# The readout weight transfers of the scan rounds, issued by SyncE instead of ScalarE

## The chip, the cores and the metric

The kernel runs on one core of a Trainium2 chip. A core has five engines with instruction streams of their own: TensorE (PE, with its weight loads shown apart as PEld), VectorE (DVE), ScalarE (ACT), GpSimd (POOL) and SyncE (SP). They work at the same time and wait for each other by semaphores. SP computes nothing in this kernel: it issues transfers. ACT issues some between its computations, POOL a few. An engine's stream is worked off in order, so whatever stands behind a wait or an issue waits too. The metric is the device time of one execution in microseconds (us).

## What is computed

A backbone of two layers on 256 context and 256 latent tokens of width 1024. In each layer a normalised and modulated input is projected for three branches that mix tokens (a bidirectional state-space scan, grouped-query attention, neighbourhood attention), these are merged, and a mixture of 16 experts follows. The change touches the readout of the scan:

```python
def s5_bidirectional(u_ctx, u_lat, lam_re, lam_im, log_dt, b_re, b_im, c_re, c_im, d_skip, need_ctx):
...
    def scan_direction(seq, d):
        lam = lax.complex(lam_re[d].astype(f32), lam_im[d].astype(f32))
        dt = jnp.exp(log_dt[d].astype(f32))[:, None]
        lam_bar = jnp.exp(lam * dt)
        b_bar = ((lam_bar - 1.0) / lam)[..., None] * lax.complex(b_re[d].astype(f32), b_im[d].astype(f32))
...
        _, states = lax.associative_scan(_recurrence_combine, (a, bu), axis=1)
        return states

    def readout(states, d):
        cm = lax.complex(c_re[d].astype(f32), c_im[d].astype(f32))
        y = jnp.einsum('blgp,ghp->blgh', states, cm).real
...
    y_lat = (readout(st_f[:, n_ctx:], 0) + readout(st_b[:, :n_lat], 1)
             + dsk * u_lat.astype(f32)).astype(u_lat.dtype)
```

There are 32 groups of 16 channels with a state of 64, and two directions.

## The kernel before, in words

All weights lie packed in HBM as slots of 128 x 2048 numbers (1 MB). SP loads them into a ring of six slots (`ring`, one semaphore `slot_in` per slot) in the order in which PE will read them. Whenever PE is done with slots, the matmul that begins the next piece of work raises `slot_used` (table `RELEASE`), and SP, which waits for that count, issues the load of the weights six places on. Before the change this is a loop on SP (lines 529 to 533): six waits and six loads in its body, and the remainder written out behind it. In a round of the scan PE reads one to four slots.

The scan works in chunks of 8 tokens (`STEP`). Its readout runs in eight rounds a layer, q = 0 to 7 (`NQ`), each for four of the 32 groups, and a ninth pass only closes the last one. The weights that carry what the tokens of a chunk give each other form a block Toeplitz matrix: one strip of 15 blocks of 16 columns holds all of it, and each of its 8 block rows is a window of 128 columns of that strip, moved by 16. In round q:

- PE multiplies coefficients `cp` with `bb` into two PSUM banks (the z matmuls, 32 of them). POOL has formed `cp` (lines 1965 to 1973, six operations of 128 x 640); it may begin the block of round q + 1 when PE is done with `y` and `yb` of round q - 1. In rounds 6 and 7 VectorE forms half of it (lines 1524 to 1526).
- ACT copies one half of z into the strip `zs` (line 1089, 16 x 512), and VectorE the other half (line 1501) and adds the skip term (lines 1503, 1505); VectorE raises `zd_done` twice. Both must first see `tm_in`: all eight transfers of the round before have landed.
- ACT waits for `zd_done` (line 1246) and, from round 2 on, for the `y` matmuls of two rounds before, which read the buffer that is to be overwritten, and then issues eight transfers (lines 1249 to 1251), one for each block row: 16 partitions x 4 x 128 numbers, 32 KB, from `zs` to `tm[:, q % 2]`, SBUF to SBUF. Each raises `tm_in` by 16.
- In round q + 1, after its z matmuls, PE waits for `tm_in` of round q (line 842) and does the `y` and `yb` matmuls (48 in all). The profile shows the z and y matmuls of a round as one run of 80.

The rest of a round is other work, woven in so that PE has something to do: a piece of the modulation (`mr`, two ring slots, whose row ACT copies out into `mrow`, line 1089, and which PE then turns into columns, `mc`), a projection of the layer (`qn`, `kn`), and in rounds 0 to 4 the normalisation and rotation of the queries and keys of one block: PE forms the mean square (`qk_ms`), ACT the square root into `rstd` (line 1099), VectorE the reciprocal (line 1804) and the product (line 1805), and PE the rotation matmul (`rope`), which stands last in the round, right before the z matmuls of the next. In layer 0 rounds 5 to 8 do a piece of the next layer's modulation instead: there PE waits between `mr` and `mc` for ACT's copy. Layer 1 has no such piece, and its projections of queries are 256 tokens wide, those of layer 0 512.

On ACT the order of a round is: copy into `zs`, wait, eight issues, (rounds 5 to 8 of layer 0: copy of the row of the next layer's modulation), square root, square of the next block, copies of projections, copy of the modulation row. All these orders are written by hand.

## Time and profile before

| | |
|---|---|
| median of 3 runs | 1886.58 us (1876.59 to 1891.76) |
| the profiled execution | 1883.41 us |
| span of its trace, first to last instruction | 1881.7 us |
| PE / DVE / ACT / POOL busy | 91% / 37% / 22% / 16% of the span |
| transfers of line 1251 | 128, of 32 KB |
| loads into the ring | 176, of 1 MB |

The busy shares count computing instructions; waiting and issuing transfers don't count. The rounds lie at about 178 to 326 us in layer 0 and at about 1248 to 1377 us in layer 1. In the timelines an instruction's idle time before it stands in brackets with the instruction that ended it; in the chain of waits "ACTq" and "SPq" mean the sequencer of the engine, as when it issues a transfer.

### The profile page before, as it was taken

To read this page: it belongs to the slowest core of one execution; us is meant where nothing else is said; L and a number is where in the kernel's file an instruction comes from. 1 tells how busy PE (TensorE), PEld (TensorE's weight loads), DVE (VectorE), ACT (ScalarE), POOL (GpSimd) and SP (SyncE) were. 2 spreads that over 40 slices of the span, in tenths; PEclk is the share of its full clock that TensorE was granted. 3 is DMA by queue.
4 is the path that set the end of the run, shared out by engine and by line. 5 is a ranking of instruction groups with operands and counts; after the bars stand their busy time and mean duration, and the time that the engine had idled before them with its cause. 6 is when DMAs were issued, how large, how long until landed. Compare 5 with 4: busy or idle time off the path is not lost.

```text
span 1881.7 us, 29185 instructions
## 1 busy us (share of the span) xinstructions
PE 1707.3 (91%) x11470; PEld 1033.7 (55%) x11470; DVE 703.5 (37%) x1564; ACT 417.6 (22%) x866; POOL 302.2 (16%) x263
## 2 busy tenths in 40 slices
PE   5999988989999999899988988998889999995697
PEld 2467555554444444455555546776557888453354
DVE  3578653660110112411101168696654111421123
ACT  4011211552000001322222251111044000331133
POOL 0004340880000000200000120035355000000000
PEclk9999998899999999999999989999689999998899
DMA  9311258409312152599999523124571436899991
GB/s 391 121 46 69 91 215 318 93 1 358 134 67 112 67 212 118 195 368 360 388 396 391 209 108 112 63 84 168 197 139 46 157 137 265 332 390 411 411 362 62
DMA packets 108138, 384.06 MB, mean 204 GB/s; under 512 B 42016, under 2 KB 61472, under 8 KB 68864
## 3 DMA queue, kind: packets, MB, share of 16 engines
q1 hardware_dynamic: 55920, 327.04, 44.6%
q10 hardware_dynamic: 47840, 24.82, 5.7%
q0 software_dynamic: 4272, 30.67, 4.7%
q8 instruction: 81, 1.33, 0.3%
q14 instruction: 25, 0.20, 0.0%
HBM read 363.09 MB, written 31.98 MB: 210 GB/s over the span
## 4 chain that ended last, share of the span: by engine, by line
PE 60%; DVE 13%; DMA 9%; SPq 6%; issue 3%; POOL 3%; ACT 3%; ACTq 3%; POOLq 0%; DVEq 0%
PE tile_ps L575 53%; SPq L520 6%; DMA arena<-sorted_in 3%; PE turn_ps L575 3%; POOL arena L1983 3%; ACTq L1251 2%; DMA vn<-in_wpack 2%; PE out_ps L575 1%; DMA ring<-in_wpack 1%; PE turn_ps L896 1%; DVE rstd L1804 1%; DVE arena L1846 1%; DMA x<-in_xT 1%; DVE arena L1538 1%; DMA arena<-in_rpb 1%
## 5 line engine op out<-in xcount | busy, mean ns | idle before, releaser
L575 PE MATMUL tile_ps<-h,ring 128*128 128x512 f32 (+1 forms) x1312 | 476.7, 518 | 8.1 <-ACT h L1106 5.0
L575 PEld LDWEIGHTS tile_ps<-h,ring 128*128 128x128 f32 x1312 | 252.6, 194 | 216.1 <-issue 200.5
L575 PE MATMUL tile_ps<-arena 128*32 128x256 f32 (+5 forms) x3152 | 278.7, 357 | 18.9 <-ACT arena L1347 4.9
L575 PE MATMUL tile_ps<-arena,ring 128*128 128x512 f32 (+1 forms) x704 | 235.3, 486 | 2.7 <-issue 2.7
L575 PEld LDWEIGHTS tile_ps<-arena 128*32 128x32 f32 (+4 forms) x3152 | 187.0, 145 | 80.2 <-issue 47.2
L575 PEld LDWEIGHTS tile_ps<-arena,ring 128*128 128x128 f32 x704 | 133.6, 190 | 96.6 <-issue 87.6
L1983 POOL TENSOR_SCALAR arena<-arena,smx 128x512 f32<-128x512 f32 (+1 forms) x96 | 129.0, 1362 | 75.1 <-DVE smx L1834 74.8
L575 PE MATMUL tile_ps<-ring,arena 128*32 128x256 f32 (+2 forms) x1008 | 95.0, 424 | 18.3 <-DMA ring<-in_wpack 13.6
L1320 ACT ACTIVATE arena<-tile_ps 128x512 f32<-128x512 f32 (+1 forms) x56 | 27.5, 491 | 347.4 <-PE tile_ps L575 347.3
L1867 DVE TENSOR_TENSOR arena<-tile_ps,arena 128x512 f32<-128x512 f32 (+1 forms) x32 | 17.9, 558 | 212.1 <-PE tile_ps L575 212.1
L1965 POOL TENSOR_TENSOR arena<-arena 128x640 f32<-128x640 f32 x16 | 22.0, 1374 | 363.9 <-PE tile_ps L575 363.8
L575 PEld LDWEIGHTS tile_ps<-ring,arena 128*32 128x32 f32 (+1 forms) x1008 | 49.5, 124 | 53.9 <-issue 36.5
L1685 DVE TENSOR_TENSOR arena<-tile_ps,arena 64x256 f32<-64x256 f32 x24 | 10.0, 417 | 175.5 <-ACT arena L1185 175.5
L1945 POOL TENSOR_SCALAR h<-h,amuls,mods 128x256 f32<-128x256 f32 x12 | 12.1, 1015 | 393.1 <-DVE h L1559 353.8
L575 PE MATMUL tile_ps<-qn,arena 128*64 128x256 f32 (+1 forms) x272 | 64.7, 393 | 11.1 <-DMA vn<-in_wpack 11.1
L575 PE MATMUL tile_ps<-ring,h 128*128 128x256 f32 (+1 forms) x384 | 72.4, 351 | 0.0
L1282 ACT ACTIVATE arena<-tile_ps,smx 128x512 f32<-128x512 f32 (+1 forms) x96 | 58.7, 616 | 56.3 <-DVE smx L1828 54.1
L575 PEld LDWEIGHTS tile_ps<-ring,h 128*128 128x128 f32 x384 | 64.4, 194 | 7.1
L896 PE MATMUL turn_ps<-con,arena 128*128 128x128 f32 x320 | 53.4, 294 | 16.1 <-DVE arena L1838 8.6
L575 PE MATMUL tile_ps<-qa,arena 128*64 128x256 f32 (+1 forms) x272 | 64.7, 393 | 0.0
L1828 DVE TENSOR_REDUCE smx<-tile_ps 128x1 f32<-128x512 f32 (+1 forms) x96 | 54.6, 599 | 26.0 <-PE tile_ps L575 24.8
L896 PEld LDWEIGHTS turn_ps<-con,arena 128*128 128x128 f32 x320 | 35.0, 145 | 51.7 <-issue 23.3
(316 smaller groups left out, 2278.0 us busy)
## 6 DMA issues: line engine op xcount, KB each, us to landing
ring<-in_wpack SPq DMA_DIRECT2D x176, 1024.0 KB, 7.4
arena<-in_wpack SPq DMA_DIRECT2D x64, 1024.0 KB, 16.2
h<-in_wpack SPq DMA_DIRECT2D x15, 1024.0 KB, 25.4
qa<-in_wpack SPq DMA_DIRECT2D x12, 1024.0 KB, 9.4
qn<-in_wpack SPq DMA_DIRECT2D x12, 1024.0 KB, 12.6
kn<-in_wpack SPq DMA_DIRECT2D x12, 1024.0 KB, 14.7
vn<-in_wpack SPq DMA_DIRECT2D x12, 1024.0 KB, 16.8
sorted_out<-arena ACTq DMA_DIRECT2D x44, 128.0 KB, 7.6
```

Source lines behind the costliest of these rows:

```text
L520: sp.dma_start(dst, src).then_inc(arrived, 16)
L575: return nc.tensor.matmul(out, lhsT, rhs, start=start, stop=stop)
L896: ins = nc.tensor.transpose(turn_ps[:, half, t * P:(t + 1) * P], probs[:, N % (LAG + 1), half, t * P:(t + 1) * P], c("ident"))
L1251: act.dma_start(tm[j * GRP:(j + 1) * GRP, q % 2], zs[:, :, a:a + P]).then_inc(tm_in, 16)
L1282: A(probs[:, N % (LAG + 1), half, 0:nk], bank((l, "sc", n, half))[:, 0:nk], ACT.Exp, bias=smx[:, 0, at:at + 1], accum_out=smx[:, 1, at:at ...
L1320: free(job, A(sig[:, n % 2, c0:], bank(job)[:, c0:], ACT.Sigmoid))
L1538: ins = TT(tmp[k], spread(came, 1, STEP), spread(pwb[:, k, 0:STEP, gs], 3, NB - 1), ALU.mult)
L1804: link(dve.reciprocal(qrs[:, t:], qrs[:, t:]))
L1828: dve.tensor_reduce(smx[:, 0, at:at + 1], bank(job)[:, 0:nk], AX.X, ALU.max, negate=True).then_inc(max_done, 1)
L1846: link(TT(b, b, spread(c("far_cols"), 1, 2 * GRID_H), ALU.add))
L1965: link(TT(o0, pv[0], cv[0], ALU.mult))
L1983: pool.tensor_scalar(v, v, smx[:, 2, at:at + 1], None, ALU.mult).then_inc(prob_done, 1)
```

## The change

SP issues the eight transfers of each round, and ACT none. ACT's waits stay where they were (`range(STEP - ON_SP)` is empty, the two waits ahead of it are kept). As SP's stream is in order, its loop over ring slots is written out: the new function `used_before_round` counts, by walking the same list of steps that the ring's releases come from, how many slots are released before the first work of round q. SP issues loads up to that count plus six, then waits for `zd_done` and `y` of two rounds before, issues the eight transfers, and goes on to the next round. For layer 0 the counts are 14, 18, 19, 23, 24, 28, 32, 36 and for layer 1 6, 10, 11, 15, 16, 20, 22, 24.

```diff
--- before.py
+++ after.py
@@ -195,6 +195,21 @@
         assert all(at[name] < done + RING for name in names), job
     assert done == len(order)
     return at, release
+
+
+def used_before_round(l):
+
+    fill, counts, done, q = projections(l), [], 0, 0
+    for job, _ in slot_steps(l):
+        while q < NQ and (job[1:] in [("mr", n, 0) for n in [MOD1 + q]] or
+                          job in in_loop(fill, q) or (job[0] == l + 1 and job[2] in next_mod(l, q))):
+            counts.append(done)
+            q += 1
+        done += RELEASE[l].get(job, 0)
+    return counts
+
+
+ON_SP = 8
 
 
 def tile_jobs():
@@ -526,14 +541,23 @@
                     sp.wait_ge(down_full[l - 1], before(sp, NEXP - SHELVES) * 2)
                 for n in range(RING):
                     load(ring[:, n, :], slot_in[n], first + n)
-                with sp.Fori(1, n_static // RING) as i:
-                    for n in range(RING):
-
-                        sp.wait_ge(slot_used, (i - 1) * RING + (base + n + 1))
-                        load(ring[:, n, :], slot_in[n], i * RING + (first + n))
-                for n in range(n_static // RING * RING, n_static):
-                    sp.wait_ge(slot_used, base + n - RING + 1)
-                    load(ring[:, n % RING, :], slot_in[n % RING], first + n)
+                at = RING
+
+                def next_slots(to):
+                    for n in range(at, to):
+                        sp.wait_ge(slot_used, base + n - RING + 1)
+                        load(ring[:, n % RING, :], slot_in[n % RING], first + n)
+                    return to
+
+                for q, used in enumerate(used_before_round(l)):
+                    at = next_slots(min(used + RING, n_static))
+                    sp.wait_ge(zd_done, 2 * (l * NQ + q + 1))
+                    if q >= 2:
+                        wait_full(sp, (l, "y", q - 2))
+                    for j in range(STEP - ON_SP, STEP):
+                        a = (STEP - 1 - j) * GRP
+                        sp.dma_start(tm[j * GRP:(j + 1) * GRP, q % 2], zs[:, :, a:a + P]).then_inc(tm_in, 16)
+                next_slots(n_static)
                 for o in range(2):
                     sp.wait_ge(out_free[o], (l + 1) * KW)
                 sp.wait_ge(glu_done, (l + 1) * KW)
@@ -1246,7 +1270,7 @@
                         act.wait_ge(zd_done, 2 * (l * NQ + q + 1))
                         if q >= 2:
                             wait_full(act, (l, "y", q - 2))
-                        for j in range(STEP):
+                        for j in range(STEP - ON_SP):
                             a = (STEP - 1 - j) * GRP
                             act.dma_start(tm[j * GRP:(j + 1) * GRP, q % 2], zs[:, :, a:a + P]).then_inc(tm_in, 16)
                     if q == NQ:
```

On SP, the ring loads of layer 0 before the change are a loop, whose last two slots read:

```order
L520 ISA [waits slot_used]
L520 DMA ring<-in_wpack 128x2048
L532 REGISTER_ALU
L520 ISA [waits slot_used]
L520 DMA ring<-in_wpack 128x2048
L529 REGISTER_ALU
L529 COMPARE_AND_BRANCH
```

After the change the same place is a straight run of loads and transfers; from the first load of layer 0 to the transfers of round 3 (`arena<-arena` is `tm` from `zs`):

```order
L535 DMA ring<-in_wpack 128x2048 x6
L535 DMA ring<-in_wpack 128x2048 [waits slot_used] x14
L559 DMA arena<-arena 16x4x128 [waits zd_done]
L559 DMA arena<-arena 16x4x128 x7
L535 DMA ring<-in_wpack 128x2048 [waits slot_used] x4
...
L535 DMA ring<-in_wpack 128x2048 [waits slot_used]
L559 DMA arena<-arena 16x4x128 [waits tile_full3,zd_done]
L559 DMA arena<-arena 16x4x128 x7
L535 DMA ring<-in_wpack 128x2048 [waits slot_used] x4
L559 DMA arena<-arena 16x4x128 [waits tile_full0,zd_done]
```

Loads and transfers now stand in one order, in which the loads freed in a round come behind that round's transfers.

On ACT, round 2 of layer 0 before the change, from the copy into `zs` to the copy of the modulation row:

```order
L1089 COPY arena<-tile_ps 16x4x128 [waits tile_full2,tm_in]
L1251 DMA arena<-arena 16x4x128 [waits tile_full3,zd_done]
L1251 DMA arena<-arena 16x4x128 x7
L1099 ACTIVATE rstd<-tile_ps,con 128x512 [waits tile_full3]
L1166 ACTIVATE qsq<-qa 128x512 [waits tile_full3]
L1129 ACTIVATE qn<-tile_ps 128x512 [waits tile_full0]
L1089 COPY mrow<-tile_ps 128x512 [waits tile_full1,tile_full2]
```

The same round after the change (lines 1089, 1099, 1129 and 1166 have become 1113, 1123, 1153 and 1190):

```order
L1113 COPY arena<-tile_ps 16x4x128 [waits tile_full2,tm_in]
L1123 ACTIVATE rstd<-tile_ps,con 128x512 [waits tile_full3,zd_done]
L1190 ACTIVATE qsq<-qa 128x512 [waits tile_full3]
L1153 ACTIVATE qn<-tile_ps 128x512 [waits tile_full0]
L1113 COPY mrow<-tile_ps 128x512 [waits tile_full1,tile_full2]
```

The square root now carries the waits that the first issue carried. The other engines' streams are the same.

## Rows read from the trace of the kernel before

**Rows 1.** The page's first line.

```profile
span 1881.7 us, 29185 instructions
```

**Rows 2.** The chain of waits over the whole span, by engine and line.

```profile
by line: PE tile_ps L575 53.1%; SPq L520 6.0%; DMA arena<-sorted_in 3.4%; PE turn_ps L575 3.3%; issue 3.0%; POOL arena L1983 2.6%; ACTq L1251 2.5%; DMA vn<-in_wpack 1.7%; PE out_ps L575 1.2%; DMA ring<-in_wpack 1.2%; PE turn_ps L896 0.8%; D
```

**Rows 3.** The chain of waits, 240.3 to 252 us: start us, us, what.

```profile
240.40 0.59 ACTq L1251
...
246.54 0.70 ACT rstd L1099
...
251.46 0.71 PE tile_ps L575 x2
```

**Rows 4.** Line 1251, whole span: issue ns min/median/max; who waited for it; landing.

```profile
L1251 ACTq DMA_DIRECT2D arena<-arena x128: 592/617/1567, 184.2 to 1366.8; - x128
...
  PE tile_ps L575: 0.7, 1
...
DMA to landing us min/median/max: 2.0/2.5/8.7
```

**Rows 5.** Timeline of PE, layer 0: start us, us, what [idle before <-ended by].

```profile
251.46 0.70 PE L575 MATMUL tile_ps<-qa,con 128*128 128x256 f32 x2 [1.20 <-DVE qa L1805]
...
283.01 1.47 PE L575 MATMUL tile_ps<-con,mrow 128*128 128x2 f32 x8 [3.36 <-ACT mrow L1089]
...
299.29 1.05 PE L575 MATMUL tile_ps<-con,mrow 128*128 128x2 f32 x8 [2.58 <-ACT mrow L1089]
...
313.52 1.29 PE L575 MATMUL tile_ps<-con,mrow 128*128 128x2 f32 x8 [2.13 <-ACT mrow L1089]
...
318.86 1.05 PE L575 MATMUL tile_ps<-con,mrow 128*128 128x2 f32 x8 [0.80 <-ACT mrow L1089]
```

**Rows 6.** Timeline of PE, layer 1, rounds 1 to 5.

```profile
1266.63 4.78 PE L575 MATMUL tile_ps<-arena 64*16 64x128 f32 x80
...
1281.06 0.70 PE L575 MATMUL tile_ps<-qa,con 128*128 128x256 f32 x2 [2.62 <-DVE qa L1805]
...
1296.08 0.70 PE L575 MATMUL tile_ps<-qa,con 128*128 128x256 f32 x2 [1.55 <-DVE qa L1805]
...
1311.96 4.79 PE L575 MATMUL tile_ps<-arena 64*16 64x128 f32 x80
...
1328.44 1.22 PE L575 MATMUL tile_ps<-ka,con 128*128 128x256 f32 x2 [2.71 <-DVE ka L1805]
1329.59 8.91 PE L575 MATMUL tile_ps<-arena 64*16 64x128 f32 x80
```

**Rows 7.** Timeline of POOL, layer 1, first and last of six operations.

```profile
1286.64 1.33 POOL L1965 TENSOR_TENSOR arena<-arena 128x640 f32<-128x640 f32 x1 [5.92 <-PE tile_ps L575]
...
1293.90 1.54 POOL L1973 TENSOR_TENSOR arena<-arena 128x640 f32<-128x640 f32 x1
```

**Rows 8.** Line 1251, 277 to 283 us (round 5, layer 0): issue and landing.

```profile
L1251 ACTq DMA_DIRECT2D arena<-arena x8: 593/618/728, 277.0 to 281.7; - x8
...
DMA to landing us min/median/max: 4.9/7.8/8.7
```

**Rows 9.** Line 520, 268 to 272 us: the four weight loads before them.

```profile
L520 SPq DMA_DIRECT2D ring<-in_wpack x4: 332/333/377, 269.3 to 271.1; - x4
...
DMA to landing us min/median/max: 4.8/8.3/12.2
```

**Rows 10.** Timeline of ACT: the next copies into the strip, and one round's issues.

```profile
291.10 0.58 ACT L1089 COPY arena<-tile_ps 16x512 f32<-16x512 f32 x1 [2.32 <-PE tile_ps L575]
...
1288.08 5.12 ACTq L1251 DMA_DIRECT2D arena<-arena  x8
...
1298.72 0.57 ACT L1089 COPY arena<-tile_ps 16x512 f32<-16x512 f32 x1 [3.45 <-PE tile_ps L575]
```

**Rows 11.** Line 520, 928 to 998 us (experts of layer 0): issue ns min/median/max.

```profile
L520 SPq DMA_DIRECT2D arena<-in_wpack x10: 328/2124/7829, 929.4 to 986.1; - x10
```

**Rows 12.** Busy time, 1304 to 1349 us: PE, PEld, DVE, ACT, POOL, clock, DMA.

```profile
1304.00:1349.00 45.00, 40.92 (x302) 27.76 (x302) 26.72 (x50) 5.46 (x11) 19.23 (x14) 0.70 0.54 195
```

## The prediction

> **What bounds the kernel now.** I read the page first, then the chain of waits, then the timelines of ACT, PE and POOL in the two stretches in which the moved transfers are issued. The span is 1881.7 us [rows 1]; the profiled execution took 1883.41 us, 3.17 us below the median of the runs shown, 1886.58 us. The chain of waits puts 53.1% of the span on PE's line 575 and 2.5%, 47 us, on ACT's sequencer at line 1251, the line that issues the transfers [rows 2]. So TensorE's stream of matmuls is the bound, and in the scan rounds it is interrupted by a chain that runs through the issuing on ACT.
>
> One such piece of the chain, round 3 of layer 0, is to be read link by link [rows 3]: the first of eight issues begins at 240.40 us, as soon as VectorE has finished the block; the square root on ACT starts only at 246.54, after the eighth; VectorE's reciprocal and product follow, and the rotation matmul that needs them starts at 251.46. An issue occupies ACT's sequencer for 0.617 us in the median, so eight in a row take 5.1 us where nothing holds them up (6.1 us here, where one took 1.57), and there are 128 = 8 x 8 x 2 of them [rows 3, 4, 10]. A transfer lands 2.0 us after its issue at the least and 2.5 us in the median [rows 4].
>
> That 47 us stands on the chain doesn't mean that 47 us can be had: once the issues are gone, what is late next ends the same waits. What can be had at most is the idle time of PE, and that has to be read round by round.
>
> **The change part by part.** ACT loses 128 issues and keeps its waits (for the block of `zs`, for `y` of two rounds before, and for `tm_in`). In every round its next work, a square root in rounds 0 to 4 and a copy of a modulation row after that, starts about 5.1 us earlier.
>
> *Layer 0, rounds 0 to 4.* PE is nearly dense here. Round 0 gains nothing, since VectorE is still busy with the scan when ACT finishes. In the others PE has its own work (a 512-wide projection) until after the square root's chain is done. The one wait that ends with VectorE's product `qa` of line 1805 is 1.20 us in round 3 [rows 5]. With the square root 5 us earlier the product is done about 246 us, before PE needs it. Term: 1.20 us.
>
> *Layer 0, rounds 5 to 7.* ACT copies a modulation row out of PSUM between two pieces of PE's work, and in these rounds the copy waits behind the issues. PE idles 3.36, 2.58 and 2.13 us for it [rows 5]. Round 8 has the same wait and no issues before it: 0.80 us [rows 5]. That is what is left. Terms: 2.56 + 1.78 + 1.33 = 5.67 us.
>
> *Layer 1, rounds 1 to 4.* Here the projections are 256 wide, rounds are short, and PE waits for the normalised queries 2.62 us in round 1, 1.55 in round 2, and 2.71 for the keys in round 4 [rows 6]. These waits go, but POOL is late next. It forms the readout coefficients of the round after next from the moment PE has finished `y`: from 1286.64 to 1293.90 + 1.54 = 1295.44, 8.80 us [rows 7]. The z and y matmuls take 4.78 us [rows 6]. If I allow 0.25 us for the two hand-overs between the engines, a round can't be shorter than 8.80 + 4.78 + 0.25 = 13.83 us. Between the z matmuls of round 1 (1266.63) and round 5 (1329.59) lie 62.96 us now [rows 6]. Three rounds at 13.83 are 41.5 us. The fourth is set by PE itself: from 1311.96 to 1328.44 without the wait of 2.71, which is 13.77, and 1.15 us to the next z, together 14.92 [rows 6]. The sum is 56.4 us. Term: 62.96 - 56.4 = 6.55 us.
>
> *Layer 1, later.* From round 5 on ACT's issues hold up nobody, except that one wait of 0.7 us of PE ends with a late landing of these transfers [rows 4], in round 6, where a weight load was issued among them. On SP the loads that are freed in a round come after its transfers. Term: 0.7 us.
>
> *What SP takes on.* SP has nothing else to do in these stretches: it waits for ring slots. It now issues eight transfers as soon as the block is ready, and weight loads freed in the same round wait behind them. I cost this at nothing, and the cover is the ring: a freed slot is filled with the weights that stand six places on, and a round reads at most four slots, so PE comes to a load about a round and a half after its slot was freed, 20 us and more. A load lands 4.8 to 12.2 us after its issue [rows 9], and is held back by at most the 5.1 us of issuing. If the cover were gone, those 5.1 us would be lost in each round that waits for its weights.
>
> The time of an issue of this form on SP is not in the trace. From below, SP issues a weight load in 0.33 to 0.38 us [rows 9]. From above, in the expert stage, where loads follow each other without a pause, an issue on SP takes 2.12 us in the median [rows 11]. I take ACT's 0.617, the same instruction with nothing like a full queue behind it. At either of the lower values the transfers are out within 5.1 us.
>
> *Slack of the transfers.* The next block may be copied into `zs` only when all eight have landed, on ACT and on VectorE. In round 5 of layer 0 the transfers start at 277.0 and ACT's next copy is at 291.10; in round 2 of layer 1 the distance is 1288.08 to 1298.72, 10.6 us [rows 8, 10]. With rounds up to 4 us shorter in layer 0 and 1.2 us in layer 1 about 9.5 to 10 us remain, against 5.1 us of issuing and 2.0 of landing: 7.1 us.
>
> Now a rule that speaks against the change. In round 5 of layer 0 four weight loads were in flight, issued at 269.3 to 271.1 and landed up to 12.2 us later, about 283.3; the transfers on ACT's queue landed 4.9 to 8.7 us after their issues [rows 8, 9]. The Trainium skill, page "DMA: Bandwidth & Descriptors", section "Queues, rings and completion order", says that each DMA engine takes packets from its queue rows in turn, and that within one row descriptors go in ring order. By that rule the transfers lose their own turn on SP's row and stand behind every load issued before them. The row says that the turn of their own bought little: 8.7 us at the worst, in part because two further loads were issued while they were under way, and on SP those come behind. On SP they can land at 277.0 + 5.1 + 2.0 = 284.1, with the four loads gone by 283.3; the next copy comes at 291.10 less the 1.20 and 2.56 gained before it, 287.3. By the rule the margin in this round is 3.2 us and the sum stays; were two more loads ahead of the transfers, the round would lose its gain of 2.56, which is part of the chance given to a slower time.
>
> *The sum.* 1.20 + 5.67 + 6.55 + 0.7 = 14.1 us. Against the profiled execution: 1883.4 - 14.1 = 1869.3 us; against the median of the runs shown, 1886.58 - 14.1 = 1872.5. I forecast 1872 us, 0.8% less. What follows the rounds (attention, merge, experts) moves forward as it stands. About 1% is what a measurement of this kernel can tell from no change (its three runs spread over 15 us), so the likeliest outcome lies within that.
>
> **The rivals.**
>
> *A larger gain, from the clock.* Between 1304 and 1349 us the granted clock is 0.70 on average [rows 12]: some 60% of the stretch went at the lower level of 1.2 GHz, the rest at 2.4 GHz. The z and y matmuls of round 5 take 8.91 us there instead of 4.78 [rows 6]; before it fell, PE had idled for 2.71 us. If PE stays at 2.4 GHz through rounds 4 and 5, 4.1 us of these matmuls and up to as much of the work behind them come back, 5 to 8 us in all: 1864 to 1867 us. For it: the idle time goes. Against: with POOL at 13.83 us a round PE still idles about 1.3 us in each (its own work in round 1 is 1281.06 - 1266.63 - 2.62 + 0.70 = 12.5 us), and where the clock falls can't be foretold.
>
> *Something else ends the waits.* VectorE's chain from the rotation to the freeing of the bank, or POOL, ends them just as late, and only the rounds 5 to 7 of layer 0 gain: 1886.6 - 5.7, about 1881 us. For it: POOL works 8.80 us in each round and VectorE a similar time, and PE would then wait for them at 15 us. Against: the chain runs through the issuing, not through POOL, and POOL's 13.83 us lie below the 15 us of a round.
>
> *Slower: SP's queue fills.* In the expert stage an issue on SP takes 2.12 us in the median and up to 7.83 us [rows 11], so the queue has a limit. Four loads and eight transfers make twelve. If the limit counts transfers rather than bytes and lies about there, the eight take 17 us in the rounds 3 and 5 of both layers, where four loads are in flight, and land 19 us after the block is ready instead of within the 9.5 to 13.7 us of slack: stalls of about 5 us twice in layer 0 and 9 us twice in layer 1, 28 us, less the gain of 14: 1886.6 + 14, about 1900 us. It decides from the point at which the last transfer lands later than 10 us after VectorE's release. For it: the queue does block its issuer. Against: in the rounds only four loads are outstanding, with SP's issues at a third of a microsecond [rows 9], and a transfer (16 x 512 numbers) is a thirty-second of a load (128 x 2048).
>
> **How the numbers follow.** Forecast (gain of 7 to 19 us) 0.54; larger gain 0.28; something else ends the waits 0.11; slower 0.07. The range must leave out no more than 0.2: it takes the forecast, most of the larger gain and of the small one, 1856 to 1886 us. The top is the small gain with a few microseconds of scatter; the bottom is twice the sum. Faster by over 1% (below 1867.7 us) comes from the larger gain and the upper end of the forecast: 0.31. Slower by over 1%: 0.06, nearly all from the full queue. Within 1%: 0.63.
>
> **What would show it.** Right: ACT's square root starts within 0.5 us of VectorE's release in every round; PE's waits for `qa` and `ka` in layer 1 are gone, and in their place stands a wait of about a microsecond for POOL ahead of z, with z to z 13.8 us; PE's waits for the modulation row in layer 0 are 0.8 us; the eight issues on SP take 0.6 us each. Wrong: PE waits for transfers of `tm` or for ring slots in these rounds, ACT's copy of the block waits for landings, issues on SP take over 1 us, or rounds of layer 1 stay at 15 us. If the sum is right in the rounds and the time still doesn't move, the shift was lost behind them.

## The result and the profile after

The changed kernel takes 1872.18 us (median of 12 runs, 1865.38 to 1877.13), beside 1890.26 us for the kernel before in the same set (12 runs, 1876.59 to 1898.66): ratio 0.9914, interval 0.9893 to 0.9934. The forecast was 1872.0 us and "within 1%". In a second set, run later (experiment e9), the ratio was 0.9879, interval 0.9854 to 0.9903. The gain is about 1%, 18.1 us in the first set and 25.5 in the second. The prediction held about 1% to be what can be told from no change; with the runs of these sets the intervals are some 0.2% wide to either side and lie clear of 1.

The profiled execution of the changed kernel took 1875.76 us. First the page's first line and the chain of waits by line, which answer to [rows 1, 2].

```profile
span 1874.1 us, 28857 instructions
```

```profile
by line: PE tile_ps L599 55.3%; SPq L535 6.3%; PE turn_ps L599 3.4%; issue 3.3%; DMA arena<-sorted_in 3.0%; POOL arena L2007 2.6%; DMA vn<-in_wpack 1.7%; DMA ring<-in_wpack 1.6%; PE out_ps L599 1.2%; PE turn_ps L920 0.9%; SPq L559 0.7%; DVE
```

ACT's issuing, 2.5% before, is gone. SP's issuing of the same transfers (line 559) stands there with 0.7%: part of the time they have become the end of the chain themselves. Line numbers have moved: 575, 1089, 1099, 1805 and 1973 are now 599, 1113, 1123, 1829 and 1997.

Round 3 of layer 0 again, as in [rows 3], in the timelines of SP, ACT and PE (start us, us, what, idle before it).

```profile
239.33 5.13 SPq L559 DMA_DIRECT2D arena<-arena  x8
```

```profile
239.79 0.69 ACT L1123 ACTIVATE rstd<-tile_ps,con 128x512 f32<-128x512 f32 x1 [4.27 <-PE tile_ps L599]
```

```profile
249.13 0.70 PE L599 MATMUL tile_ps<-qa,con 128*128 128x256 f32 x2
```

The square root starts 0.46 us after the first issue, where it came 6.14 us after it, and the rotation on PE has no idle time in front. The transfers themselves, line 559 over the whole span (issue ns, who waited, landing), to be read against [rows 4]:

```profile
L559 SPq DMA_DIRECT2D arena<-arena x128: 585/595/1401, 184.0 to 1363.5; - x128
...
  ACT arena L1113: 4.8, 2
  PE tile_ps L599: 1.6, 3
...
DMA to landing us min/median/max: 2.0/2.0/8.8
```

An issue takes 0.595 us in the median, where it took 0.617 on ACT. But twice a landing is now the last thing that ACT's copy of the next block waits for, and three times PE waits for one, 1.6 us in all. (Of ACT's 4.8 us of idle time most is not the landing's: PE's z came only just before it.) The waits of PE in layer 0 after the change, against [rows 5]:

```profile
275.89 1.05 PE L599 MATMUL tile_ps<-con,mrow 128*128 128x2 f32 x8 [0.81 <-ACT mrow L1113]
...
281.98 2.93 PE L599 MATMUL tile_ps<-arena 64*128 64x64 f32 x48 [0.48 <-DMA arena<-arena]
...
290.09 1.05 PE L599 MATMUL tile_ps<-con,mrow 128*128 128x2 f32 x8 [0.79 <-ACT mrow L1113]
...
296.50 2.93 PE L599 MATMUL tile_ps<-arena 64*128 64x64 f32 x48 [0.81 <-DMA arena<-arena]
...
303.08 1.05 PE L599 MATMUL tile_ps<-con,mrow 128*128 128x2 f32 x8 [0.81 <-ACT mrow L1113]
...
310.02 1.94 PE L599 MATMUL tile_ps<-ring,csil 128*32 128x512 f32 x8 [1.20 <-DMA ring<-in_wpack]
```

The waits for the modulation row are 0.8 us each, where they were 3.36, 2.58 and 2.13. New are two waits for transfers of `tm`, one of 1.20 us for weights, and 0.78 us of idle time ahead of the z matmuls in each of rounds 6 and 7, for which the profile names no releaser. In layer 1, against [rows 6]:

```profile
1283.62 4.79 PE L599 MATMUL tile_ps<-arena 64*16 64x128 f32 x80 [1.78 <-POOL arena L1997]
...
1327.64 4.78 PE L599 MATMUL tile_ps<-arena 64*16 64x128 f32 x80 [0.67 <-POOL arena L1997]
...
1338.66 8.98 PE L599 MATMUL tile_ps<-arena 64*16 64x128 f32 x80 [3.41 <-POOL arena L1992]
...
1354.25 6.47 PE L599 MATMUL tile_ps<-arena 64*16 64x128 f32 x80 [1.25 <-issue]
```

The waits for queries and keys (2.62, 1.55, 2.71) are gone and POOL stands ahead of z, as forecast for the next in line, but not in every round. The z and y matmuls of round 5 run at full speed now (4.78 us against 8.91), those of round 6 don't (8.98).

For all kernels below, one measure from the timeline of PE: from the first z matmul of round 1 to the last y matmul of round 7, in each layer, and the stretch between the two layers' rounds, in us of the one profiled execution.

| kernel | median us (runs) | ratio, interval | layer 0 | between | layer 1 |
|---|---|---|---|---|---|
| before | 1890.26 (12) | 1 | 125.6 | 942.0 | 110.7 |
| before again (e5) | 1888.96 (1) | | 128.9 | 946.0 | 108.6 |
| changed | 1872.18 (12) | 0.9914, 0.9893 to 0.9934 | 118.9 | 952.1 | 99.6 |
| changed again (e9) | 1865.12 (6) | 0.9879, 0.9854 to 0.9903 | 118.2 | 942.0 | 99.5 |
| layer 0 alone (e1) | 1880.52 (10) | 0.9950, 0.9924 to 0.9976 | 114.3 | 953.2 | 107.1 |
| layer 1 alone (e2) | 1877.43 (11) | 0.9934, 0.9909 to 0.9958 | 124.8 | 950.0 | 99.6 |
| loads held only (e3) | 1890.29 (12) | 0.9992, 0.9967 to 1.0017 | 128.8 | 942.6 | 110.7 |
| four and four (e4) | 1864.93 (6) | 0.9851, 0.9816 to 0.9886 | 115.6 | 949.0 | 95.6 |
| four and four again (e10) | 1866.23 (6) | 0.9887, 0.9859 to 0.9915 | 116.2 | 943.6 | 99.9 |
| ACT issues later (e6) | 1914.41 (6) | 1.0132, 1.0103 to 1.0160 | 148.7 | 949.4 | 108.5 |
| four and four, ACT later (e7) | 1878.68 (12) | 0.9937, 0.9914 to 0.9960 | 125.6 | 943.0 | 92.6 |
| POOL shortened (e8) | 1873.72 (4) | 0.9911, 0.9879 to 0.9943 | 122.5 | 949.3 | 105.0 |
| mixed (e11) | 1871.44 (6) | 0.9896, 0.9873 to 0.9919 | 115.9 | 952.8 | 98.8 |
| ACT later, loads held (e12) | 1910.39 (6) | 1.0104, 1.0080 to 1.0128 | 149.0 | 941.9 | 105.5 |

In the first pair of profiles the rounds gained 6.7 + 11.1 = 17.8 us, the stretch between lost 10.1, and the span fell by 7.6. A row shows one execution, which need not be near the median beside it: that of e7 was the fastest of its twelve (1866.64 us), that of e8 the slowest of its four (1879.87).

### The profile page after: what moved, and what is told of

It is laid out like the page before. It is cut to its first block, busy times and chain, and to the rows that moved or that the text cites. A ratio compares the mean times of both kernels' runs of the same rounds, so it can differ in the third digit from the quotient of the medians.

```text
span 1874.1 us, 28857 instructions
## 1 busy us (share of the span) xinstructions
PE 1707.6 (91%) x11470; PEld 1038.0 (55%) x11470; DVE 707.4 (38%) x1564; ACT 417.8 (22%) x866; POOL 303.7 (16%) x263
## 4 chain that ended last, share of the span: by engine, by line
PE 62%; DVE 11%; DMA 9%; SPq 7%; POOL 4%; issue 3%; ACT 2%; ACTq 0%; POOLq 0%; DVEq 0%
PE tile_ps L599 55%; SPq L535 6%; PE turn_ps L599 3%; DMA arena<-sorted_in 3%; POOL arena L2007 3%; DMA vn<-in_wpack 2%; DMA ring<-in_wpack 2%; PE out_ps L599 1%; PE turn_ps L920 1%; SPq L559 1%; DVE arena L1870 1%; DMA x<-in_xT 1%; DMA arena<-in_rpb 1%; DVE arena L1515 1%; DVE smx L1852 1%
## 5 line engine op out<-in xcount | busy, mean ns | idle before, releaser
L599 PE MATMUL tile_ps<-ring,arena 128*32 128x256 f32 (+2 forms) x1008 | 95.5, 422 | 19.3 <-DMA ring<-in_wpack 12.9
L599 PE MATMUL tile_ps<-qn,arena 128*64 128x256 f32 (+1 forms) x272 | 65.3, 396 | 12.7 <-DMA vn<-in_wpack 12.6
L920 PE MATMUL turn_ps<-con,arena 128*128 128x128 f32 x320 | 53.8, 295 | 17.7 <-DVE arena L1862 10.1
```

The lines of the kernel that those rows point to most:

```text
L599: return nc.tensor.matmul(out, lhsT, rhs, start=start, stop=stop)
L920: ins = nc.tensor.transpose(turn_ps[:, half, t * P:(t + 1) * P], probs[:, N % (LAG + 1), half, t * P:(t + 1) * P], c("ident"))
```

## The experiments

Theory: ACT's sequencer held back the square root and the row copies, and nothing else is gained. Rivals: order or pace of SP's loads; the clock; a loss in SP's queue.

**e1 and e2, one layer at a time.** `ON_SP` becomes a list by layer; where it is 0, SP's loop and ACT's issues are as before.

In e1 it is [8, 0], in e2 [0, 8].

```diff
-ON_SP = 8
+ON_SP = [8, 0]
...
```

> Transfers on SP in layer 0 alone; layer 1 issues them on ACT as before. If the gain is what the rows of the rounds say (ACT's issuing ends waits of PE), the stretch from the z matmuls of round 1 to the end of y of round 7 in layer 0 falls from 125.6 us to about 119 and that of layer 1 stays at about 110.7; the time falls by 6 to 7 us (ratio about 0.9965). Rival, the weight loads that now stand behind transfers in SP's queue cost most of it again at the end of layer 0: the time falls by less than 3 us, with waits for ring slots in the rounds 7 and 8. Rival, the clock and not the waits: layer 0 falls by something other than 5 to 8 us and the stretches behind it move by several us.

> Transfers on SP in layer 1 alone. If the waits for the normalised queries and keys are what goes, the stretch from the z matmuls of round 1 to the end of y of round 7 in layer 1 falls from 110.7 us to between 99 and 104 and layer 0 stays at about 125.6; the time falls by 7 to 11 us (ratio 0.994 to 0.996). With the run on layer 0 alone the two gains add up to that of the whole change (ratio 0.991). Rival, POOL ends the waits just as late: layer 1 falls by less than 3 us, and ahead of each z stands a wait for POOL as long as the old one for the queries. Rival, the clock: most of the fall lies in the rounds 4 to 7, in matmuls that went at the lower level before, and can be missing in this run altogether.

Measured: ratios 0.9950 and 0.9934, 9.6 and 12.7 us off a median of 1890.08; together 22 us, beside 18.1 and 25.5 for the whole change. Each layer's rounds shorten where its transfers have moved. Layer 0 in e1 fell by 11.3 us, with a wait for weights of 0.51 us; the rival of a loss in SP's queue expected under 3 us and falls. In e1 the untouched layer 1 also differed by 3.6 us, which is the scatter of one profile. The clock rival's signs came too: layer 0 fell by more than 8 us in e1, and of the 11.1 us in e2 6.4 lie behind the start of round 5. Split into PE's idle and busy time, layer 0 in e1 lost 4.2 us of idle time, and its matmuls took 7.1 us less at a granted clock of 0.96 instead of 0.89; in layer 1 in e2 these are 5.7 and 5.3 us, at 0.84 instead of 0.81.

**e3, the loads alone.** `ON_SP = 0`: SP's loads are written out and held by the waits, the transfers stay on ACT.

> The transfers stay on ACT; SP's loads are written out and held by the same waits for the block, as in the changed kernel, without a transfer among them. If the gain comes from taking the issues off ACT, nothing changes: ratio 1.000 within 0.003, L0 rounds 125.6 us, L1 rounds 110.7. Rival, the order or the pace of SP's loads (fewer of them in flight beside the transfers) gives part of the gain: ratio 0.997 or less, with landings of the transfers under 5 us in round 5 of layer 0 where they took up to 8.7. Rival, holding the loads back costs: ratio over 1.003, with waits of PE for ring slots.

Ratio 0.9992, with waits for the modulation row of 5.08, 2.58 and 1.77 us still there. Holding the loads, and writing out SP's loop, is worth nothing while ACT issues.

**e5, the kernel before once more**, for the 10 us lost between the layers.

> The kernel before, profiled once more. In the first pair of profiles the rounds of the two layers gained 17.8 us while the span fell by 7.6 us; 10 us were lost between the end of layer 0's rounds and the first z of layer 1 (942.0 us in the kernel before, 949 to 953 us in the four kernels with transfers on SP). If that part of the program simply varies with the clock from execution to execution, this profile can show 947 us or more there, with rounds of 125 to 129 and 110 to 111 us as before. Rival, the change itself costs 7 to 11 us there: 942 us once more.

It shows 946.0, neither of the two figures; e9, the changed kernel once more, then shows 942.0. So the stretch takes 942 or 952 us with the same code; in e2 and e6, where layer 0's loads and issues stay on their engines, it takes 950.0 and 949.4. One place where they part is this group of matmuls in the projections ahead of layer 1's rounds, in the timelines of PE of before, changed, and changed again:

```profile
1175.05 7.08 PE L575 MATMUL tile_ps<-h,ring 128*128 128x512 f32 x16
```

```profile
1175.34 9.58 PE L599 MATMUL tile_ps<-h,ring 128*128 128x512 f32 x16
```

```profile
1166.44 7.08 PE L599 MATMUL tile_ps<-h,ring 128*128 128x512 f32 x16
```

The same sixteen matmuls take 2.5 us more in one execution. What is to be compared is the rounds, and the medians.

**e4 and e10, four transfers each on ACT and SP** (`ON_SP = 4`).

> Four transfers of a round on ACT, four on SP. ACT's square root then comes about 2.5 us after the block instead of 5.1 or 0. If POOL is what is late next in layer 1, the waits for queries and keys (up to 2.7 us) are nearly gone with half the issues too, and layer 1 keeps most of its gain; in layer 0 the waits for the modulation row come back by 0 to 1 us each, while SP's loads stand behind four transfers instead of eight, so that the wait of 1.2 us for the weights of round 8 shrinks: the same time as the whole change within 3 us (ratio about 0.992). Rival, the gain goes with the number of issues left on ACT: half of it, ratio about 0.9955, with waits for qa and ka of about half their old length. Rival, SP's queue costs several us in the whole change: half beats it, ratio under 0.990.

> The plain split, four transfers on ACT and four on SP, once more. If it beats the whole change, its ratio is under 0.989 and lies 3 us or more under the kernel of the run before; in layer 1 the stretch from z of round 1 to the end of y of round 7 is 95 to 97 us against 99.6. Rival, the first set (six runs) was favourable: ratio 0.989 to 0.993.

Ratios 0.9851 and 0.9887, with 0.9914 and 0.9879 for the change: they can't be told apart, and the lead of the first set did not come back. In layer 0 the loss by issues left on ACT shows in one round only (3.27 us of PE's idle time in e4, 3.08 in e10); in layer 1 PE still waits 1.52 us for the keys in e4. e4 also puts the two queues side by side: in round 5 of layer 0, with the same weight loads in flight, the landing of SP's four and of ACT's four.

```profile
L559 SPq DMA_DIRECT2D arena<-arena x4: 592/596/963, 271.7 to 273.6; - x4
...
DMA to landing us min/median/max: 4.6/4.9/5.2
```

```profile
L1275 ACTq DMA_DIRECT2D arena<-arena x4: 600/759/1547, 271.7 to 273.9; - x4
...
DMA to landing us min/median/max: 4.7/5.2/6.2
```

A queue of their own bought ACT's transfers nothing in this round. e10 shows layer 1 with the clock at its upper level, 2.4 GHz, throughout (rounds 1 to 4, columns as in [rows 12]; then the waits of PE):

```profile
1255.90:1312.10 56.20, 49.64 (x499) 36.75 (x499) 39.61 (x78) 9.42 (x19) 34.27 (x24) 1.00 0.52 175
```

```profile
1270.08 4.78 PE L599 MATMUL tile_ps<-arena 64*16 64x128 f32 x80 [1.78 <-POOL arena L1997]
...
1283.96 4.78 PE L599 MATMUL tile_ps<-arena 64*16 64x128 f32 x80 [1.64 <-POOL arena L1997]
...
1297.94 4.79 PE L599 MATMUL tile_ps<-arena 64*16 64x128 f32 x80 [1.74 <-POOL arena L1997]
...
1312.08 4.79 PE L599 MATMUL tile_ps<-arena 64*16 64x128 f32 x80 [0.69 <-POOL arena L1997]
```

POOL stands ahead of z in each of the four rounds, and they take 56.2 us (14.2, 13.9, 14.0 and 14.1). The prediction had 56.4, three of 13.83 and one of 14.92.

**e6, all eight stay on ACT, behind its square root or row copy.**

```diff
                         act.wait_ge(zd_done, 2 * (l * NQ + q + 1))
                         if q >= 2:
                             wait_full(act, (l, "y", q - 2))
-                        for j in range(STEP):
-                            a = (STEP - 1 - j) * GRP
-                            act.dma_start(tm[j * GRP:(j + 1) * GRP, q % 2], zs[:, :, a:a + P]).then_inc(tm_in, 16)
...
                         if q < KW:
                             head_squares(l, q + 1, c0)
+                    if q < NQ:
+                        for j in range(STEP):
+                            a = (STEP - 1 - j) * GRP
+                            act.dma_start(tm[j * GRP:(j + 1) * GRP, q % 2], zs[:, :, a:a + P]).then_inc(tm_in, 16)
```

> All eight transfers stay on ACT, but ACT does its square root (rounds 0 to 4) or copies its modulation row first and issues afterwards; SP is as in the kernel before. If what the change gains is that ACT is free when the block is ready, and nothing else, this gains as much: layer 0 from 125.6 to 119 us or less, layer 1 from 110.7 to 95 to 100, ratio 0.985 to 0.992. If in addition SP's queue costs something in the change (transfers behind weight loads, weight loads behind transfers), this beats the change, 0.988 or less, without the waits for the weights of round 8 and for landings. Rival, the later issuing costs as much as it saves: the copy of the next block waits for landings, ratio over 0.994.

The theory fell here: 24 us slower. Its first half holds. From z of round 1 to z of round 5 the kernel takes 68.2 us in layer 0 and 58.3 in layer 1 (266.89 - 198.73 and 1355.09 - 1296.82), as the changed kernel does (69.1 and 58.2; before 71.6 and 63.0, in e5 69.8 and 62.8). So layer 1 shows it clearly, while in layer 0 the difference is hardly more than the scatter. The waits for the modulation row are about 0.8 us in rounds 5 to 7 here as well. The loss is in the later rounds of layer 0, whose matmuls also go slower after the long waits: of the 23.1 us there 17.1 are idle time of PE and 6.0 longer matmuls, at a granted clock of 0.83 instead of 0.89. PE, ACT and VectorE in round 5 of layer 0 and PE in round 6:

```profile
291.92 5.39 PE L575 MATMUL tile_ps<-arena 64*128 64x64 f32 x48 [9.34 <-DMA arena<-arena]
...
316.47 5.39 PE L575 MATMUL tile_ps<-arena 64*128 64x64 f32 x48 [7.38 <-DMA arena<-arena]
```

```profile
276.34 6.13 ACTq L1262 DMA_DIRECT2D arena<-arena  x8
...
291.69 0.57 ACT L1089 COPY arena<-tile_ps 16x512 f32<-16x512 f32 x1 [8.53 <-DMA arena<-arena]
```

```profile
272.01 1.25 DVE L1506 TENSOR_TENSOR arena<-arena 16x64 f32<-16x64 f32 x1
```

The block is ready at 273.26, ACT issues at 276.34, behind a row copy that waited for PE, and the last transfer lands at 291.7. In the changed kernel the last of this round landed at 281.8. The three microseconds of later issuing are the smaller part of that: SP issued two loads just before these transfers and two among them (274.8, 276.3, 279.2 and 280.0), the changed kernel none between 268 and 279.3 us, when its eight were out. Landing of the eight in e6 and in the changed kernel:

```profile
L1262 ACTq DMA_DIRECT2D arena<-arena x8: 592/640/1232, 276.3 to 281.8; - x8
...
DMA to landing us min/median/max: 6.7/8.1/9.8
```

```profile
L559 SPq DMA_DIRECT2D arena<-arena x8: 595/596/947, 273.9 to 278.7; - x8
...
DMA to landing us min/median/max: 2.5/3.2/4.9
```

In layer 1 nothing stands ahead of the issues in round 5, and yet PE waits 5.90 us. There e6 and the changed kernel differ only in the queue and in what SP does meanwhile: four weight loads go out some 7 us ahead of the transfers in both. Here the landings were, in e6 and in the changed kernel:

```profile
L1262 ACTq DMA_DIRECT2D arena<-arena x8: 592/617/626, 1359.7 to 1364.2; - x8
...
DMA to landing us min/median/max: 5.5/7.2/9.4
```

```profile
L559 SPq DMA_DIRECT2D arena<-arena x8: 591/595/757, 1332.3 to 1336.7; - x8
...
DMA to landing us min/median/max: 3.7/5.1/6.0
```

In e6 SP issued two further loads while ACT was issuing; on SP these come behind. So the change does two things: it frees ACT, and it makes the weights wait for the transfers.

**e12, the same with SP's loads held until the block is ready** (e6 with SP's loads as in e3).

> All eight transfers on ACT behind its square root or row copy, as in the run that was 25 us slower, but SP's loads are held until the block is ready. If that run lost its time because weight loads freed in the round were issued ahead of and among the transfers, holding them gives part of it back: the waits of 9.3 and 7.4 us in layer 0 and 5.9 us in layer 1 fall under 4 us, ratio under 1.003. If the time was lost by issuing 2 to 3 us late alone, nothing changes: 1.010 to 1.016.

```profile
292.73 5.39 PE L599 MATMUL tile_ps<-arena 64*128 64x64 f32 x48 [9.17 <-DMA arena<-arena]
...
1366.46 5.38 PE L599 MATMUL tile_ps<-arena 64*128 64x64 f32 x48 [3.73 <-DMA arena<-arena]
```

In layer 1 the wait falls from 5.90 to 3.73 us, as expected; in layer 0 it does not, since the loads are held for the block and not for the transfers, which ACT issues 3 us after it, so that two loads are out before and two more among them. Ratio 1.0104, the rival's, and its interval overlaps that of e6: the landings show what loads among the transfers cost, the times of the two kernels don't tell it apart from the late issuing.

**e7, four and four, ACT's behind its own work, and e11, the same with all eight on SP in the rounds 5 to 7 of layer 0.**

e11 against e7:

```diff
-ON_SP = 4
+def on_sp(l, q):
+    return STEP if l == 0 and q > KW else STEP // 2
...
```

> Four transfers on SP and four on ACT, ACT's after its square root or row copy. If issuing held back by ACT's work and issuing split over two engines are both right, this has neither the wait of 3.3 us for the modulation row that the plain split has in round 5 of layer 0 nor the landing waits of the whole change: ratio 0.984 or less, layer 0 at 112 to 115 us. Rival, the plain split owes its time to a favourable clock in layer 1: ratio 0.988 to 0.991, rounds 6 and 7 of layer 1 with z and y matmuls of 6 to 9 us again.

> The split in which ACT issues its four after the square root, but with all eight on SP in the rounds 5 to 7 of layer 0. If the waits for landings that the late split had there (3.9, 1.2 and 2.4 us) came from issues on ACT behind its copy of the modulation row, with weight loads issued in between, they go, layer 0 takes 113 to 119 us instead of 125.6 and layer 1 stays at 92 to 96: ratio 0.984 to 0.988. Rival, the waits come from the traffic in these rounds whoever issues: over 0.991.

e7: layer 0 takes 125.6 us, with waits for landings of 3.89, 1.24 and 2.40 us, and layer 1 the shortest of all, 92.6; the median is 1878.68. Neither expectation held. With all eight on SP in those rounds (e11) the waits shrink to 0.52 and 0.24 us and layer 0 takes 115.9, so the late issues on ACT, with SP's loads going out among them, were their cause; layer 1 took 98.8 with the same code as in e7, missing the 92 to 96 expected. Ratio 0.9896, between the two expectations. No version beats the change beyond the intervals.

**e8, POOL shortened.**

```diff
+                        if l:
+                            link(TT(o0, o0, ctmp, ALU.add))
+                            TT(o1, pv[1], cv[0], ALU.mult).then_inc(cp_done, 1)
+                        else:
...
```

> The changed kernel, in which POOL leaves out two of its six operations in rounds 0 to 4 of layer 1 (the second half of the readout coefficients isn't completed, so the output is another). If POOL is what is late next in layer 1, as the sum says, its waits ahead of z in rounds 2 and 5 (1.78 and 0.67 us) go and the stretch from z of round 1 to z of round 5 falls from 58.2 us towards PE's own work, by 2 to 5 us. Rival, VectorE or PE is late at the same time: less than 1 us.

POOL's waits are gone, and from z of round 1 to z of round 5 it takes 60.8 us, not less than 58.2 but more. The place is the clock (columns as in [rows 12]):

```profile
1268.10:1328.90 60.80, 57.62 (x497) 41.65 (x496) 38.13 (x76) 9.41 (x20) 22.32 (x16) 0.86 0.45 156
```

PE is busy 57.6 of 60.8 us at a granted clock of 0.86; in e10 it was busy 49.6 of 56.2 at 1.00. A run that takes POOL out of the way can't show what POOL costs when the clock falls at the same time. Nor did PE's idle time go: it is 3.2 us of these four rounds, 3.6 in the changed kernel, as PE now waits for VectorE (line 1814) ahead of the projection in each round, 1.00, 0.99, 0.62 and 0.57 us. That is what the rival said. That POOL is next in line is shown by e10's waits, not by e8.

**e9, the changed kernel once more.**

> The changed kernel once more, for a second profile and for a comparison in the same set as the three that follow. Ratio 0.990 to 0.993. If the clock and not the waits sets what the rounds 1 to 5 of layer 1 gain, this profile has again a granted clock under 0.9 in the rounds 2 and 3 of layer 1 (0.88 and 0.77 in the first one, where the kernel before had 1.00 and 0.88) and again 58 us from z of round 1 to z of round 5. Rival, that clock was an accident of one execution: 56 to 57 us.

Ratio 0.9879, a little better than expected, rounds 1 to 4 of layer 1 again 58.3 us. The clock there, rounds 2 and 3 of layer 1, in before, changed, and changed again (the last line ends 2.15 us before its round does):

```profile
1281.70:1296.70 15.00, 12.46 (x125) 9.12 (x124) 9.01 (x19) 2.21 (x5) 8.41 (x6) 1.00 0.20 52
1296.70:1312.00 15.30, 14.22 (x127) 10.34 (x128) 9.01 (x19) 2.47 (x5) 8.40 (x6) 0.89 0.84 328
```

```profile
1283.60:1297.50 13.90, 13.88 (x124) 10.41 (x125) 7.83 (x18) 2.16 (x5) 8.47 (x6) 0.88 0.20 51
1297.50:1313.50 16.00, 15.45 (x125) 11.08 (x124) 9.03 (x19) 2.55 (x6) 8.50 (x6) 0.79 0.88 341
```

```profile
1272.00:1286.00 14.00, 13.76 (x124) 10.39 (x124) 8.11 (x18) 2.05 (x5) 8.60 (x7) 0.88 0.20 54
1286.00:1300.00 14.00, 13.38 (x111) 10.50 (x114) 9.05 (x19) 2.07 (x5) 8.54 (x7) 0.76 0.88 329
```

Both executions of the changed kernel have it, so it isn't an accident of one; but four and four had 0.88 over the rounds 1 to 4 in e4 and 1.00 in e10 with the same code (59.1 and 56.2 us).

## Why the prediction was right, and where its terms were off

**The cause.** Right. ACT's issuing held back its next work: e1 and e2 shorten the layer in which it is taken away, e3 changes nothing, and e6 reaches the same rounds 1 to 4 of layer 1, and the same short waits for the row in layer 0, by the order on ACT alone. That shows what ended the waits; it doesn't show why the matmuls became faster as well, which is about half of the gain.

**The sum, 14.1 us, was too large for what it counted, and the time fitted by luck.** The three runs shown had 1886.58 us, the 12 runs of the set 1890.26, 3.7 more; the measured difference is 18.1 us, 4.0 more than the sum. The two nearly cancel. The rounds of the two pairs of profiles gained 17.8 and 19.8 us, but the sum was one of waits. By terms, with the part that is idle time of PE:

| term | forecast | first pair | idle part | second pair | idle part |
|---|---|---|---|---|---|
| layer 0, rounds 1 to 4 | 1.2 | 2.5 | 1.2 | 1.6 | 1.3 |
| layer 0, from round 5 | 5.7 | 4.2 | 1.6 | 9.1 | 2.3 |
| layer 1, rounds 1 to 4 | 6.55 | 4.7 | 5.4 | 4.5 | 5.4 |
| layer 1, from round 5 | 0.7 | 6.3 | 0.4 | 4.6 | 2.5 |

Waits gave 8.6 and 11.4 us in place of 14.1. The other 9.2 and 8.4 us are the same matmuls taking less time. Both layers in the first pair, before and changed (columns as in [rows 12]):

```profile
199.01:324.63 125.62, 114.43 (x954) 65.52 (x953) 64.79 (x132) 17.18 (x29) 42.03 (x30) 0.89 0.59 210
1266.63:1377.28 110.65, 95.55 (x867) 69.50 (x868) 63.53 (x129) 12.69 (x26) 43.43 (x30) 0.81 0.53 186
```

```profile
198.37:317.28 118.91, 110.55 (x954) 65.94 (x953) 67.51 (x132) 17.15 (x29) 43.36 (x30) 0.93 0.63 233
1269.41:1368.98 99.57, 90.25 (x867) 66.61 (x868) 64.62 (x129) 13.06 (x26) 43.98 (x30) 0.84 0.56 200
```

PE's idle time is the safer reading: in layer 0 it is 11.2 to 12.9 us in the four profiles with ACT issuing all eight there in the old order (before, e5, e2, e3) and 7.0 to 9.3 in the four with SP issuing all eight (changed, e9, e1, e8). Its busy time overlaps, 112.2 to 116.9 us against 107.3 to 115.6. That the clock is higher with the change on the whole is borne out by the runs of e9's set: over the span it averages 0.964, against 0.956 in the kernel before. Whether it is higher because the waits are shorter isn't shown.

**"Layer 1, later": the mis-sized term, 0.7 us against 6.3 and 4.6.** In the first pair nearly all of it is the clock: from z of round 5 to the end the granted clock is 0.64 and 0.72 on average in the two executions before, and 0.74 in both after; the round that PE enters after the 2.71 us wait for the keys now runs at the upper level, and the fall comes a round later. This is the mechanism of the rival called a larger gain, which had 5 to 8 us for it, so the forecast's time was reached with a part of that rival's gain. The size is not sure: in e1, whose layer 1 is that of the kernel before, the stretch took 43.7 us, beside 47.7, 45.8 and 47.8 (before, e5, e3) and 41.3 in the changed kernel.

**"Layer 1, rounds 1 to 4": right in its bound, 56.4 us, but reached only at full clock.** e10 shows 56.2 us with POOL ahead of every z. In the changed kernel the clock took 1.8 us of it back in both executions.

**"Layer 0, rounds 5 to 7": right in its waits, 0.8 us each, and wrong in its sum.** Against the 5.7 us taken out stand new ones: 0.48 and 0.81 us for landings, 1.20 for weights (0.69, 1.09 and 1.05 in e9), and twice the 0.78 us without a releaser. The idle time fell by 1.6 and 2.3 us only; the rest of what these rounds gained is shorter matmuls, at a granted clock of 0.89 in both where it was 0.84 and 0.77.

**"Slack of the transfers": wrong.** I put the next copy of the block at 287.3 us, 10.3 after the block was ready at 277.0. The round shortened by 5.3 us (z to z from 17.38 to 12.12) and not by the 2.56 of its wait, as the two groups of 16 matmuls beside that wait, 3.35 and 3.64 us before, took 1.92 each. The issues began at 273.86 and the z matmuls whose result is copied at 279.58; as the copy comes 2.0 us after their start where nothing holds it up (267.46 and 269.47 in the round before), it was due at 281.6, 7.7 us after the first issue. ACT's two copies that ended on a landing, in rounds 6 and 7:

```profile
281.76 0.57 ACT L1113 COPY arena<-tile_ps 16x512 f32<-16x512 f32 x1 [2.23 <-DMA arena<-arena]
...
296.28 0.57 ACT L1113 COPY arena<-tile_ps 16x512 f32<-16x512 f32 x1 [2.55 <-DMA arena<-arena]
```

The margin of 3.2 us was none: the copies came 0.2 and 0.5 us late (the second was due at 293.77 + 2.0), and PE's y matmuls 0.48 and 0.81. e6 shows what stands behind this edge: issues three microseconds later, with loads among them, and PE waits nine.

**"The cover is the ring, 20 us and more": wrong at the end of layer 0.** SP's timeline behind round 7's transfers:

```profile
303.27 3.05 SPq L535 DMA_DIRECT2D ring<-in_wpack  x4
```

The first of these loads, weights of round 8, goes out at 303.27, behind the eight transfers, and PE wants it at 308.8 (307.76 + 1.07), 5.5 us later: 1.20 us of waiting. Elsewhere in the rounds the cover held.

**The rule that was weighed.** Ring order on SP's row was priced as a danger. The rows of e4 show SP's transfers landing as early as ACT's, and e6 shows that loads issued meanwhile delay the transfers of the other queue just as well. The Trainium skill, page "DMA: Bandwidth & Descriptors", section "Queues, rings and completion order", states more than I used: the semaphore increment of a transfer lands only after every earlier write of that DMA engine, across its queues. And the Trainium skill, page "Trainium Kernel Development and Optimization", section "Key Constraints", says that issuing from several engines only saves the sequencer's issue time. The landings of e4 agree with both (4.6 to 5.2 us on SP, 4.7 to 6.2 on ACT), though they don't show how they come about. By these the order of issue over both queues was the thing to look at, and it spoke for the change.

**The slower rival, a full queue on SP**, did not show: 595 ns an issue in the median, 1401 at the most.

## What to carry to other kernels

Before transfers are taken off a computing engine, list both things that this changes: what stood behind the issues on that engine, and which other transfers can now get in front or no longer can. Reordering on the old engine gave the first, but its transfers went out later and with loads among them: 24 us lost instead of a gain. And where waits are removed round by round, work out the slack of what is left with the round as it will be, all its gains taken out, not just the one of the wait in question. A gain read from two profiles should be split into idle and busy time of the engine that bounds the kernel: a sum of waits forecasts only the first, and here it was about half.

## What was not expected of the hardware

The granted clock sets several microseconds here and differs between executions of the same code: e4 and e10 took 59.1 and 56.2 us for four rounds (0.88 and 1.00), and the stretch between the layers took the changed kernel 952 us once and 942 the other time. In the changed kernel it fell to 0.88 in a round in which PE was busy for 13.88 of 13.90 us, where it had been 1.00 with 12.46 of 15.00; in layer 1's round 5 of the kernel before it fell after a wait. What decides it in these rounds wasn't settled. And in the one round compared, transfers of 32 KB on a queue of their own (4.7 to 6.2 us) landed no earlier than those queued behind weight loads (4.6 to 5.2).
